# Decays of a state-space scan from running sums spread by DMA, with more of the next projection between its steps

**Profile.** How to read it: one execution, slowest core, us unless ns; L and a number is a source line. 1 busy time by engine, 2 the same in 40 slices (tenths; PEclk the granted TensorE clock), 3 DMA queues, 4 the chain that set the end, 5 groups by cost and what they waited for, 6 DMA issues and landing times.

```text
span 1343.4 us, 16757 instructions
## 1 busy us (share of the span) xinstructions
PE 1214.7 (90%) x6414; PEld 682.4 (51%) x6414; DVE 457.9 (34%) x1019; ACT 328.4 (24%) x840; POOL 210.2 (16%) x269
## 2 busy tenths in 40 slices
PE   4999998999999999969999788999888969989787
PEld 2456654555545554446555444753455546555443
DVE  1442078543237760361111114122364351111114
ACT  4212364200022300231111113213353231111112
POOL 1000022200123601011122102052001011111201
PEclk9998999999999999969999999999999969999999
DMA  9995920576920128269999998860313479999994
GB/s 342 376 380 190 340 67 1 210 263 216 366 92 1 63 73 329 79 246 392 419 418 419 420 410 321 275 63 3 141 63 116 178 258 413 418 419 420 419 404 186
DMA packets 94306, 342.83 MB, mean 255 GB/s; under 512 B 12654, under 2 KB 16468, under 8 KB 69409
## 3 DMA queue, kind: packets, MB, share of 16 engines
q1 hardware_dynamic: 73680, 309.47, 58.9%
q0 software_dynamic: 13664, 25.47, 6.9%
q10 hardware_dynamic: 6897, 6.97, 1.5%
HBM read 340.05 MB, written 28.43 MB: 274 GB/s over the span
## 4 chain that ended last, share of the span: by engine, by line
PE 67%; DMA 18%; DVE 6%; issue 4%; ACT 2%; POOL 2%; SPq 0%; ACTq 0%; DVEq 0%; POOLq 0%
PE bank L888 59%; DMA ring<-in_moe_w_down_dram 9%; PE bank L892 5%; DMA ring<-in_moe_w_up_dram 3%; PE bank L919 2%; DMA expert_rows<-arena,scr 2%; DMA ring<-in_ev_w_in_dram 2%; DMA arena<-expert_rows 1%; DMA ring<-in_w_ada_dram 1%; POOL ring L2742 1%; POOL hT L2745 1%; ACT ring L2029 1%; POOL arena L2745 0%; PE bank L965 0%; DVE arena L2609 0%
## 5 line engine op out<-in xcount | busy, mean ns | idle before, releaser
L888 PE MATMUL bank<-ring,arena 128*64 128x256 f32 (+3 forms) x2592 | 428.7, 434 | 38.2 <-DMA ring<-in_moe_w_up_dram 14.4
L888 PEld LDWEIGHTS bank<-ring,arena 128*64 128x64 f32 (+1 forms) x2592 | 214.7, 145 | 218.7 <-issue 113.6
L888 PE MATMUL bank<-hT,ring 128*128 128x384 f32 (+4 forms) x960 | 299.1, 469 | 3.0 <-DVE hT L2158 1.7
L888 PEld LDWEIGHTS bank<-hT,ring 128*128 128x128 f32 (+1 forms) x960 | 176.4, 191 | 122.3 <-issue 16.0
L888 PE MATMUL bank<-arena 128*64 128x256 f32 (+8 forms) x856 | 138.7, 400 | 16.1 <-DVE arena L2500 8.1
L888 PEld LDWEIGHTS bank<-arena 128*64 128x64 f32 (+4 forms) x856 | 67.7, 150 | 67.6 <-issue 40.9
L2549 DVE TENSOR_TENSOR hT<-hT,bank 128x256 f32<-128x256 f32 x32 | 13.5, 421 | 249.9 <-ACT hT L1920 249.9
L1920 ACT ACTIVATE hT<-bank 128x256 f32<-128x256 f32 x32 | 12.3, 384 | 238.7 <-PE bank L888 238.7
L892 PEld LDWEIGHTS bank<-cst,hT 128*128 128x128 f32 x368 | 49.3, 195 | 41.9 <-issue 38.7
L892 PE MATMUL bank<-cst,hT 128*128 128x128 f32 x368 | 61.9, 305 | 6.5 <-DVE arena L2520 4.3
L2554 DVE COPY arena<-bank 128x512 f32<-128x512 f32 x32 | 22.1, 692 | 124.1 <-PE bank L888 104.6
(11 more groups left out here) (323 smaller groups left out, 1159.9 us busy)
## 6 DMA issues: line engine op xcount, KB each, us to landing
ring<-in_moe_w_up_dram SPq DMA_DIRECT2D x28, 2048.0 KB, 21.1
ring<-in_moe_w_down_dram SPq DMA_DIRECT2D x26, 2048.0 KB, 19.7
ring<-in_w_ada_dram SPq DMA_DIRECT2D x24, 2048.0 KB, 15.7
ring<-in_moe_w_gate_dram SPq DMA_DIRECT2D x24, 2048.0 KB, 22.5
ring<-in_ev_w_in_dram SPq DMA_DIRECT2D x10, 2048.0 KB, 12.7
arena<-in_moe_w_gate_dram SPq DMA_DIRECT2D x8, 2048.0 KB, 16.3
arena<-in_moe_w_down_dram SPq DMA_DIRECT2D x6, 2048.0 KB, 21.8
ring<-in_ev_w_out_dram SPq DMA_DIRECT2D x4, 2048.0 KB, 17.4
```

The costliest lines, as they stand in the source:

```text
L888: return nc.tensor.matmul(out, lhsT, rhs, start=start, stop=stop_, skip_group_check=True)
```

**Starting point.**

| what | value |
|---|---|
| measured time, median of 3 | 1350.33 us (1347.05 to 1352.32) |
| profiled execution's own time | 1345.9 us |
| its span, mean granted clock | 1343.4 us, 0.974 |
| PE busy | 1214.7 us (90%) |
| DVE busy | 457.9 us (34%) |
| ACT busy | 328.4 us (24%) |
| POOL busy | 210.2 us (16%) |
| last chain: PE, DMA, DVE | 67%, 18%, 6% of the span |

**Task.**

```python
def ssd_chunked(x, dt, Bm, Cm, A, init):
    ...
    xdt = (x * dt[..., None]).reshape(b, nc, T, H, P)
    ...
    cs = jnp.cumsum((dt * A).reshape(b, nc, T, H), axis=2)
    causal = jnp.tril(jnp.ones((T, T), dtype=bool))[None, None, :, :, None]
    decay_in = jnp.exp(jnp.where(causal, cs[:, :, :, None, :] - cs[:, :, None, :, :], -jnp.inf))
    cb = jnp.repeat(jnp.einsum('bclgn,bcsgn->bclsg', Cc, Bc), rep, axis=-1)
    y_diag = jnp.einsum('bclsh,bcshp->bclhp', cb * decay_in, xdt)
    ...
    final, entering = lax.scan(step, init, (jnp.moveaxis(states, 1, 0), jnp.moveaxis(chunk_decay, 1, 0)))
    ...
    y_off = jnp.einsum('bclhn,bchpn->bclhp', Ch, entering) * jnp.exp(cs)[..., None]
    return (y_diag + y_off).reshape(b, L, H, P), final

def even_mixer(h, init_state, w_in, ...):
    proj = h @ w_in
    z, xbc, dt_raw, hy = jnp.split(proj, ...)
    xbc = jax.nn.silu(dwconv_centred(xbc, conv_w, conv_b))
    ...
    y, final = bidirectional_ssd(xs, dt_raw, Bm, Cm, A_log, dt_bias, init_state)
    y = y + xs.astype(jnp.float32) * d_skip.astype(jnp.float32)[:, None]
    y = rmsnorm(y * jax.nn.silu(z), g_ssd)
    parts = jnp.split(dwconv_centred(hy, hy_conv_w, hy_conv_b), 1 + HY_ORDER, axis=-1)
    filters = hyena_filters(L, hy_w1, hy_b1, hy_w2, hy_b2, hy_w3, hy_freq)
    u = parts[0]
    for o in range(HY_ORDER):
        u = parts[o + 1] * long_conv(u, filters[:, o], hy_bias[o])
    return jnp.concatenate([y, u], axis=-1) @ w_out, final
```

**Modification.** The running sums of both directions are computed once for all chunks (`cs`, six small products with heads on the partitions), copied by ScalarE and written to a DRAM buffer. For each of the twelve steps a DMA on the queue that also loads the weights reads eight rows of 128 sums back, to all 128 partitions at once, into one of three buffers of 1,024 numbers a partition. ScalarE subtracts the sum at each partition's own token from them (eight activations with a bias, in place), VectorE takes the minimum of the two directions, and ScalarE its exp. The addition of the two weighted score parts moves from VectorE to GpSimd. The two matmuls of a step that gave the decays are gone, with their bank. Four banks in place of two are kept for the hyena projection, and 28 pieces in place of 14 lie in the scan: four before its first step and two in each; the scan's other results rotate through four banks instead of six. Some semaphores are merged, which is left out of the diff.

```diff
--- before.py
+++ after.py
@@ -102,7 +102,7 @@
 STATE_AFTER = {-1: 0, 0: 1, 1: 2, 2: 3}
-FILL_BANK = (ADA_BANK, ADA_BANK - 1)
+FILL_BANK = (ADA_BANK, ADA_BANK - 1, ADA_BANK - 2, ADA_BANK - 3)
 OFF_AFTER = {1: (1, 0), 3: (1, 1), 5: (2, 0), 6: (2, 1)}
@@ -160,14 +160,14 @@
                 job(("btk", t), "act")
+                if t == 0:
+                    for d in range(2):
+                        job(("cs", d), "act")
             elif t == NT:
...
     for step in range(-1, len(QUADS)):
-        if step + 1 < len(QUADS):
-            t, q = QUADS[step + 1]
-            job(("E", t, q), "act")
         if step >= 0:
@@ -186,7 +186,7 @@
         for c in range(KD):
-            job(("hy", q, c), "act", ("hy", q, c // 4) if c % 4 == 3 else None, FILL_BANK[c] if (q, c) in ((0, 0), (0, 1)) else None)
+            job(("hy", q, c), "act", ("hy", q, c // 4) if c % 4 == 3 else None, FILL_BANK[c] if q == 0 and c < len(FILL_BANK) else None)
             if (q, c) == (0, 1):
@@ -326,7 +326,7 @@
             scan = JOB[("cb", 0)] <= i <= JOB[("ss", "ssd")]
-            bank = at = (at + 1) % (FILL_BANK[1] if scan else ADA_BANK if i < JOB[("ada", 1, 11)] else 8)
+            bank = at = (at + 1) % (FILL_BANK[-1] if scan else ADA_BANK if i < JOB[("ada", 1, 11)] else 8)
         banks.append(bank)
@@ -459,6 +459,7 @@
 
+        runs_d = nc.dram_tensor("runs", (NT, 2, HEADS, P), F32).ap()
         gates_d = nc.dram_tensor("gates", (2, 2, 2, D), F32).ap()
@@ -502,19 +503,22 @@
         lent = [ring[:, SSD_SLOT * SLOT + 512 * i:SSD_SLOT * SLOT + 512 * i + 512].rearrange("p (h l) -> p h l", h=4) for i in range(6)]
-        rfs, rbs = (area(11520, 4, P), lent[0]), (area(12032, 4, P), lent[1])
-        expEs, m2 = (area(12544, 4, P), lent[2]), area(13568, 4, P)
+        runs = [area(11520, 2, 512)] + [ring[:, SSD_SLOT * SLOT + 1024 * i:SSD_SLOT * SLOT + 1024 * i + 1024].rearrange("p (d m) -> p d m", d=2)
+                                        for i in range(2)]
+        decays, m2 = [x[:, 0, :] for x in runs], area(13568, 4, P)
+        runs_out = area(15616, 2, T)
         mdecs = (area(13056, 4, P), rstdw[:, :].rearrange("p (h l) -> p h l", h=4))
         yoffs = ((area(14592, 512), area(14080, 512)),
-                 tuple(ring[:, SSD_SLOT * SLOT + 512 * i:SSD_SLOT * SLOT + 512 * i + 512] for i in (3, 4)))
+                 (area(12544, 512), ring[:, SSD_SLOT * SLOT + 2048:SSD_SLOT * SLOT + 2560]))
         eoff = scr[:, 536:600].rearrange("p (t n) -> p t n", t=2)
...
         stok = [area(16640, KD, P), area(17664, KD, P)]
-        stouts = (lent[5], lent[3], lent[4], area(14080, 4, P))
+        stouts = (lent[5], area(12544, 4, P), lent[4], area(14080, 4, P))
         dts = scr[:, 0:96].rearrange("p (d t h) -> p d t h", d=2, t=NT)
         dta = scr[:, 96:192].rearrange("p (t d h) -> p t d h", d=2, t=NT)
+        here = scr[:, 96:192].rearrange("p (t n) -> p t n", t=NT)
         wexp = scr[:, 192:384].rearrange("p (t n) -> p t n", t=NT)
@@ -856,6 +860,16 @@
                             sp.dma_start(outs_d[l][c * T:(c + 1) * T, :], K["k_zero"]).then_inc(S("blank"), 16)
+                    for n, (t, q) in enumerate(QUADS):
+                        if n == 0:
+                            sp.wait_ge(S("scan_out"), 16 * 2)
+                            sp.wait_ge(S("xbc"), KX)
+                        elif n < 3:
+                            sp.wait_ge(done, LAST_USE[LOADS[SSD_NEXT - NSLOT]] + 1)
+                        else:
+                            sp.wait_ge(S("mm"), n - 2)
+                        sp.dma_start(runs[n % 3], runs_d[t, :, 4 * q:4 * q + 4, :].rearrange("d h l -> d (h l)").partition_broadcast(P))\
+                            .then_inc(S("runs_in%d" % (n % 3)), 16)
                 if k == LOAD_AT[("ada", 0, 3)]:
@@ -1054,8 +1068,14 @@
                     token_tiles(c - Z_SCAN)
+                    if c == Z_SCAN:
+                        pe.wait_ge(S("dta"), 1)
+                        for d, sums in enumerate((upto, since)):
+                            ps = open_bank("cs", d)
+                            for t in range(NT):
+                                last = mm(ps[0:HEADS, cols(t)], dta[:, t, d, :], sums, True, True)
+                            last.then_inc(done, 1)
                 elif c == Z_SCAN + NT:
-                    pe.wait_ge(S("dta"), 1)
                     for t in range(NT):
@@ -1091,14 +1111,6 @@
                 last.then_inc(done, 1)
-
-            def decays(step, t, q):
-
-                ps = open_bank("E", t, q)
-                rf, rb = rfs[step % 2], rbs[step % 2]
-                pe.wait_ge(S("rfb"), 2 * (step + 1))
-                mm(ps[:, :], after, rf.rearrange("p h l -> p (h l)"), True, False)
-                mm(ps[:, :], before, rb.rearrange("p h l -> p (h l)"), False, True).then_inc(done, 1)
 
@@ -1128,7 +1140,7 @@
 
-            ahead = [(c, k) for c in range(2) for k in range(KD - 1)]
+            ahead = [(c, k) for c in range(len(FILL_BANK)) for k in range(KD - 1)]
 
@@ -1140,9 +1152,7 @@
             for step in range(-1, len(QUADS)):
-                if step + 1 < len(QUADS):
-                    decays(step + 1, *QUADS[step + 1])
-                hy_ahead(1 if step >= 0 else 2)
+                hy_ahead(2 if step >= 0 else 4)
                 if step >= 0:
@@ -1235,7 +1245,7 @@
                         arrived(("hy", q, c // 4))
-                    if q == 0 and c < 2:
+                    if q == 0 and c < len(FILL_BANK):
                         open_bank("hy", 0, c)
@@ -1752,21 +1762,23 @@
                     A_(xbcT[:, c - 1, LP:T], cacc[:, (c - 1) % 2, LP + PAD:T + PAD], ACT.Silu).then_inc(S("xbc"), 1)
...
             act.wait_ge(S("dtin"), 16 * 3)
...
 
...
                 t, q = QUADS[n]
-                for d, (dst, m) in enumerate(((rfs[n % 2], upto), (rbs[n % 2], since))):
+                act.wait_ge(S("runs_in%d" % (n % 3)), 16 * (n // 3 + 1))
+                for d in range(2):
                     for j in range(4):
-                        last = A_(dst[:, j, :], m, ACT.Copy, scale=dta[:, t, d, 4 * q + j:4 * q + j + 1])
-                    last.then_inc(S("rfb"), 1)
-
-            act.wait_ge(S("dta"), 1)
+                        at = runs[n % 3][:, d, j * P:(j + 1) * P]
+                        h = d * HEADS + 4 * q + j
+                        last = A_(at, at, ACT.Identity, bias=here[:, t, h:h + 1])
+                last.then_inc(S("ramped"), 1)
+
             act.wait_ge(S("xbc"), KX)
@@ -1780,14 +1792,22 @@
                     if t == 0:
-                        ramps(0)
+                        for d in range(2):
+                            full(act, "cs", d)
+                            A_(runs_out[0:HEADS, d, :], bank("cs", d)[0:HEADS, 0:T], ACT.Copy).then_inc(taken["act"], 1)
+                        took(act, "cs", 1)
+                        for d in range(2):
+                            act.dma_start(runs_d[:, d].rearrange("t h l -> h t l"), runs_out[0:HEADS, d, :].rearrange("p (t l) -> p t l", t=NT))\
+                               .then_inc(S("scan_out"), 16)
                 elif c == Z_SCAN + NT:
...
                         full(act, "wt", t)
+                        A_(here[:, t, :], bank("wt", t)[:, 64:96], ACT.Copy, scale=-1.0)
                         if t:
...
                         A_(wexp[:, t, :], bank("wt", t)[:, 0:64], ACT.Exp).then_inc(taken["act"], 1)
-            ramps(1)
+                    took(act, "wt", NT - 1)
+                    ramps(0)
 
@@ -1796,7 +1816,7 @@
                     act.dma_start(outs[2][0, 0, d, g * 8:(g + 1) * 8].rearrange("(c h) q n -> (h q) c n", h=2), stout)\
-                       .then_inc(S("state_out"), 16)
+                       .then_inc(S("scan_out"), 16)
                 if d == 0:
@@ -1804,14 +1824,14 @@
             for n, (t, q) in enumerate(QUADS):
-                full(act, "E", t, q)
-                if n >= 2:
-                    act.wait_ge(S("mm"), n - 1)
-                A_(expEs[n % 2].rearrange("p h l -> p (h l)"), bank("E", t, q)[:, :], ACT.Exp).then_inc(taken["act"], 1)
+                act.wait_ge(S("dve_scan"), 2 * n + 1)
+                A_(decays[n % 3], decays[n % 3], ACT.Exp).then_inc(S("decayed"), 1)
+                if n == 0:
+                    ramps(1)
+                if STATE_AFTER.get(n - 1, 2) < 2:
+                    take_state(STATE_AFTER[n - 1])
                 if n + 2 < len(QUADS):
                     ramps(n + 2)
-                if STATE_AFTER.get(n - 1, 2) < 2:
-                    take_state(STATE_AFTER[n - 1])
             took(act, "y", NT - 1, 3)
@@ -2228,15 +2248,15 @@
                 hs, mdec = slice(4 * q, 4 * q + 4), mdecs[step % 2]
-                link(TT(mdec, over(cbf[:, q // 2, :], 4, False), over(dts[:, 0, t, hs], P), mult))
-                dve.wait_ge(S("m2"), step + 1)
-                TT(mdec, mdec, m2, add).then_inc(S("m2_used"), 1)
+                dve.wait_ge(S("ramped"), step + 1)
```

(51 more changed lines are left out.)

**Predicted.** TensorE was taken as the scan's tighter engine before the change, VectorE as its bound after. Savings of 7 us in the scan and 4.5 behind it, less 1 for the sums, gave 10.5 us, to 1340 us, range 1329 to 1350.

**Outcome.** The kernel now needs 0.88% more time.

The changed kernel takes 1361.88 us (median of 4, 1360.41 to 1364.96) against 1351.32 us (1347.05 to 1353.0) for the kernel before: a ratio of 1.0088, 95% interval 1.0064 to 1.0112. It is slower by 10.6 us. The forecast was 1340 us, range 1329 to 1350.

The account below looks back on a forecast made before the run.

Parts of the forecast that it names:

- the sums ahead of it cost about 1 us: Ahead of the scan: the running sums were to add about 1 us.
- slow copies: In every scan step: copies landing after 5 us or more; at 6.4 us a step, kernel 1356 us; slower given 0.09.
- TensorE is the tighter one: In the scan: TensorE busy about nine tenths, VectorE four fifths; TensorE's need falls from about 61 to 49 us, 7 saved.
- VectorE's total: In the scan: VectorE's work stays at 55 us and then bounds the scan, expected with waits at 60 us.
- ScalarE's ramps: In each scan step: ramps, spread copy and its buffer allow about 4 us a step and stay below the bound.
- The part behind the scan: Behind the scan: 9.3 us of TensorE's work gone, some 4.8 us waited for filter parameters, 4.5 us saved.

**Why the prediction was wrong.**

**The main cause.** The changed kernel is slower because its scan starts later, and because the scan itself got no shorter (67.7 us instead of 65.9): what the new way of making the decays adds to some steps is at least what TensorE's relief takes from others. Times are counted here from the same instruction in the input projection. The first multiplication by a decay comes at 42.8 us instead of 33.2: 9.6 of the 11.6 us by which the rest of the projection is late behind the scan. The largest single part is the first spread copy, which landed 26.4 us after its issue among 6 MB of zero fills of the expert rows, issued just ahead of it, where the usual copy takes 5.0 us. With the fills moved to a stretch in which the DMA engines idle, the first multiplication came at 37.5 us, and the kernel took 1358.79 us instead of 1361.88 (ratios to the kernel before 1.0062 and 1.0088, with overlapping intervals); the kernel before did not change by the same move (1.0004).

**The step that failed first: "the sums ahead of it cost about 1 us", and nothing else ahead of the scan.** The sums' products did cost 1.4 us, but 9.6 us were lost there. The prediction feared slow copies, as a wait in every step, and not for the first one alone; in the changed kernel none of the later ones stands in the chain of waits, and their median to landing was 5.0 us. The late first copy is 5.3 us (42.8 - 37.5). With it on time, 4.3 us are left (37.5 - 33.2). TensorE then reached the first chunk's scores 31.7 us behind the common instruction instead of 28.9: 1.4 us for the sums' products, and about as much for the granted clock, 0.95 instead of 1.00 over that stretch. Why the clock was lower there no run shows. The remaining 1.5 us is the first step itself, in which the multiplication waited 1.24 us for GpSimd's addition. In that run the chain goes on through the second copy, which was issued at 175.4 us, when TensorE was done with the weights in its buffer, and took 4.8 us to land.

**The step that failed in the middle: "TensorE is the tighter one", so relief shortens the scan by 7 us.** A busy share of nine tenths was read as a bound for the whole scan, and what the new way adds to a step was put at nothing. With half of the decay products left out of the old kernel, TensorE was busy for 8.0 us less in the scan, the scan went from 65.9 to 62.8 us, and the kernel took 1349.75 against 1351.24 us (ratio 0.999, 0.9975 to 1.0006). In the changed kernel the scan takes 67.7 us, 1.8 us more than before. From one multiplication by a decay to the next, in us:

| stretch | 1 | 2 | 3 | 4 | 5 | 6 | 7 | 8 | 9 | 10 | 11 |
|---|---|---|---|---|---|---|---|---|---|---|---|
| before | 7.90 | 8.77 | 6.69 | 7.34 | 2.92 | 6.75 | 6.57 | 5.00 | 3.06 | 3.59 | 3.58 |
| before, half the products | 7.04 | 8.43 | 6.69 | 7.33 | 3.78 | 6.25 | 5.72 | 4.67 | 3.06 | 3.05 | 3.06 |
| changed | 9.28 | 8.81 | 6.87 | 7.08 | 3.79 | 4.93 | 5.71 | 4.97 | 4.19 | 4.19 | 4.18 |

So TensorE did hold some steps of the old kernel and not others. The relief gave the changed kernel 2.7 us in the sixth and seventh stretch (up to 1.6 of it scatter: the old kernel with its fills moved took 5.11 us in the sixth). The first stretch lost 1.4 us, the fifth 0.9 and the last three 2.3. VectorE's total, forecast at 55 us and measured at 56.9, is no bound either: with the skip term (VectorE's product of the input with `ssd_d`, added to the outputs) left out of the changed kernel, it was busy for 5.6 us less and the scan took 66.9 us. What binds is the order of single steps over the engines, and it differs along the scan. The chain of waits of the changed kernel has, from the first to the second step, ScalarE's fixed order: eight subtractions for step 1, the state copies, and eight subtractions for step 2, all ahead of the second exponential:

```profile
190.97 2.06 ACT arena L1824 x4
193.03 2.31 ACT ring L1779 x8
195.34 0.53 ACT ring L1828
195.89 0.69 DVE rstd L2280
```

The prediction had put ScalarE's ramps (these subtractions), the copy and its buffer at about 4 us a step without a row for it, and so out of the way; here the ramps are in the chain. At the end of the scan it is a loop of four, minimum, product, GpSimd's addition and multiplication, with nothing of TensorE in it:

```profile
242.24 0.69 DVE rstd L2280
242.93 1.45 DVE ring L2252
244.38 0.61 DVE arena L2253
245.06 1.28 POOL arena L2727
246.43 0.69 DVE arena L2280
```

That is 4.19 us from one multiplication to the next (246.43 - 242.24); in the kernel before, the last steps stood 3.6 us apart (237.12 - 233.54 = 3.58):

```profile
233.54 0.68 DVE L2260 TENSOR_TENSOR arena<-arena 128x512 f32<-128x512 f32 x1
...
237.12 0.68 DVE L2260 TENSOR_TENSOR rstd<-rstd,ring 128x512 f32<-128x512 f32 x1
```

With the addition back on VectorE (and the fills issued behind the copies) one late step fell from 4.20 to 3.67 us, but the scan was longer still, 72.4 against 68.8 us. That the minimum, which took 1.45 us beside GpSimd, and the way over GpSimd are what the late steps lost is read from the chain; no run takes the minimum away.

**The part behind the scan: right in mechanism, wrong in size.** The forecast said that TensorE would wait some 4.8 us for filter parameters that are only requested at the end of the scan, and that 4.5 of 9.3 us would be left. Its sum had a slip: the issue at 244.92 us and 5.8 us to landing give 250.7 us and not 251.7, which would have made the wait 3.8 us. TensorE waited 5.94 us, and after that idle stretch the granted clock was 0.70: the filter product took 1.54 us instead of 0.85, one piece 1.65 where the one ahead of the wait took 0.81, and the modulation products 4.23 instead of 3.64. From start to start the three took 7.27 us instead of 5.03, 2.2 us more; a further 1.06 us TensorE waited for ScalarE. 5.9 + 2.2 + 1.1 = 9.2 us, as good as all of the 9.3 us that had been moved. The stretch took 20.3 us, as before (20.2), so the 4.5 us forecast here did not come. With 14 pieces instead of 28 in the scan the kernel took 1365.92 us, ratio 1.0111 against 1.0088 with overlapping intervals, and its trace was 2.1 us later at the same block: the 14 more pieces bring 2 to 3 us.

**Sum.** Forecast: -7 in the scan, -4.5 behind it, +1 ahead of it, -10.5 us. In the traces: +1.8, +0.1 and +9.6, together +11.5 us; timed +10.6 us. What is left with the first copy on time, about 8 us (ratio 1.0062), is the sums' products and the clock ahead of the scan, the first step and the longer late steps; these were read from the traces and not each taken away in a run of its own, so that their shares stay open.

**What to carry to other kernels.**

Before work is taken off a busy engine, leave half of it out and see whether the time moves: here one such run would have told that the relief had little to give, 3.1 us in the scan for 8.0 us of busy time. When values go through DRAM on their way, look at what the DMA engines carry at the moment of the first copy and not at the usual landing time; here a second queue was no way around bulk traffic, and another place in time was, once it met no other loads. And work that is pulled ahead of a wait whose own start does not move mostly lengthens that wait: here 9.3 us of it brought 2 to 3.

**What the runs showed of the hardware.**

A 512 KB copy took 26.4 us to land behind 6 MB of fills on its own queue, and 25.5 us when it was issued on another queue; beside no bulk traffic it took 5.0 us. The small loads of the filters' frequencies took 8.9 to 9.7 us with the fills in flight, and 5.7 to 7.3 us without, in the kernel before and the changed one.

VectorE's minimum and product of two tensors took 0.68 us alone and up to 1.53 us beside GpSimd's product. In the timeline of the changed kernel (start, length), the minimum ends 0.55 us behind GpSimd's instruction, as if it had begun only then:

```profile
238.05 0.69 DVE L2280 TENSOR_TENSOR arena<-arena,ring 128x512 f32<-128x512 f32 x1 [0.47 <-POOL arena L2727]
238.09 1.55 POOL L2722 TENSOR_TENSOR arena<-arena,scr 128x512 f32<-128x512 f32 x1
...
238.66 1.53 DVE L2252 TENSOR_TENSOR arena<-arena 128x512 f32<-128x512 f32 x1
```

GpSimd's instruction began at 238.09 and ended at 239.64; VectorE's ran to 240.19. The Trainium skill, page "SBUF — State Buffer", section "Who interferes with whom", says that a VectorE instruction with two inputs in SBUF contends with a GpSimd instruction that reads SBUF; this trace agrees. Over the scan VectorE was busy for 56.9 us where it was 53.0, with one instruction less.
